# Latent attention: the squares of the memory on GpSimd in place of ScalarE

## Chip, cores and metric

One core of a Trainium2 chip. The metric is the device time of one execution in microseconds, the median of several runs. The engines are named TensorE (PE, with its weight loads PEld), VectorE (DVE), ScalarE (ACT), GpSimd (POOL) and SyncE (SP, which issues the DMAs).

## The reference, cut to what matters

The program is two networks of two layers each, on 512 positions of width 1024, in fp32. The second network's layers have a mixer of four branches, one of them a latent attention (`mla`), and then a cross attention to a memory of 256 rows, whose rows are normalised first:

```
def rms_norm_2(x, g):
    y = xf * lax.rsqrt(jnp.mean(xf * xf, axis=-1, keepdims=True) + EPS)
    return (y * g).astype(x.dtype)

for l in range(DEPTH):
    ...
    y_d = mla(ud, cos, sin, ...)          # 4 heads, softmax(q k) v, no mask
    ...
    x = x + cat @ w_out[l]
    hq = rms_norm_2(x, g_xq[l])
    mn = rms_norm_2(mem, g_mem[l])        # mem: 256 rows of width 1024
    q = (hq @ x_wq[l])...
    kv = (mn @ x_wkv[l])...
```

What is concerned here is `xf * xf` for `mem`: the squares of the memory and their sum over the 1024 features.

## The kernel before, in words

Activations lie transposed: features on the 128 partitions, positions along the free dimension. The memory is 8 parts (`KC` = 8) of 128 features by 256 rows. Each part c needs four operations, all in class `Prep`: `high` (L509, ScalarE: the part times its gain, rounded), `square` (L515, ScalarE), `low` (L519, VectorE: what the rounding left) and `add` (L526, VectorE: the running sum of squares, from part 1 on). Part 0's square goes straight into the sum; the others go by turns into two buffers, so that square c from part 3 on waits for addition c - 2. The products of high and low parts with weights come in the next stage.

This work is done inside the stage of the latent attention, `second_attention`, once in each of the two layers. The softmax part is `attention_work`, here with one map per unit. A unit n is one head and one block of 128 queries against 512 keys; there are 16 units, in the order of heads 0 and 1 in turn and then 2 and 3. Each engine has its own program, in which the order of the instructions is written out by hand; engines meet only at semaphores. For unit n:

- TensorE makes the scores (L704), in pairs of units.
- VectorE takes the row maximum (L802) and scales it (L805).
- ScalarE takes the exponential with its row sum (L766).
- VectorE takes the reciprocal of the row sum (L815).
- GpSimd scales the exponentials to probabilities (L840).
- TensorE transposes them (L713); ScalarE copies the transpose out of PSUM (L775), four steps behind.
- After each pair of heads TensorE multiplies with the values (L719) and ScalarE copies the result (L784).

Within step n VectorE has this order: maximum and scale of unit n; then, from step 3 on, `low` of part n - 3 and, from step 4 on, `add` of part n - 3; then the reciprocal of unit n - 1. ScalarE has: exponential of unit n; copy of transpose n - 4; then, in steps 2 to 9, `high` and `square` of part n - 2; in steps 10, 12 and 14 the `high` part of a weight tile (L356). GpSimd has: scaling of unit n; after units 12 and 14 the `low` part of a weight tile (L365). The memory's 1 MB is loaded by one DMA at the start of the stage. A barrier of all engines ends the stage.

Of the kernel before, what the change touches and what calls it, by code (L numbers as in the profile page):

```python
# [18 lines left out]
ALU = mybir.AluOpType  # L19
# [7 lines left out]
KC = D // P  # L27
# [360 lines left out]
class Norms:  # L388
# [56 lines left out]
    def low(self, eng, m):  # L445

        n_, o, hl = self.splits[m]
        eng.wait_ge(self.sem("norm_high"), m + 1)
        eng.tensor_tensor(hl[1], o, hl[0].bitcast(F32), ALU.subtract).then_inc(self.sem(f"norm_low_{m % 2}"), 1)
# [47 lines left out]
class Prep:  # L497
# [13 lines left out]
    def square(self, act, c):  # L511
        if c >= 3:
            act.wait_ge(self.sig("added"), c - 2)
        out = self.squares[c % 2] if c else self.acc
        act.activation(out, self.xs[c], ACT.Square).then_inc(self.sig("square"), 1)  # L515

    def low(self, dve, c):
        dve.wait_ge(self.sig("high"), c + 1)
# [59 lines left out]
def build(nc, x_in, w1, small1, const_in, p_in, w2, small2, masks_in, mem_in, pos_in, out):  # L578
    sem = Semaphores(nc)
# [266 lines left out]
    def attention(weights, prefetch, work, before=None):  # L846

        run_pe, run_act, run_dve, run_pool = work
        with nc.Block() as block:
            @block.sync  # L850
            def _(sp):
                if before:
                    before(sp)
                weights.load(sp, prefetch)

            @block.tensor
            def _(pe):
                run_pe(pe)

            @block.scalar  # L860
            def _(act):
                run_act(act)

            @block.vector
            def _(dve):
                run_dve(dve)

            @block.gpsimd
            def _(pool):
                run_pool(pool)  # L870
        sem.stage_end()
# [1408 lines left out]
    def memory_prep():  # L2280

        def half(slot, c):
            return S[:, slot + c // 2, (c % 2) * MEM:(c % 2) * MEM + MEM]

        parts = [tuple(R[first + c // 2][:, (c % 2) * MEM:(c % 2) * MEM + MEM] for first in (MEM_HIGH, MEM_LOW)) for c in range(KC)]
        return Prep(sem, "mem", [half(MEM_RAW, c) for c in range(KC)], [s2("g_mem", c) for c in range(KC)], parts,
                    S[:, MEM_SQ, 0:MEM], [half(MEM_SQ + 1, c) for c in range(2)])

    def second_attention(layer, weights, memory):

        base = weights.used

        def before(sp):
            sp.dma_start(S[:, MEM_RAW:MEM_RAW + 4, :].rearrange("p a (b n) -> p (a b) n", b=2), mem_in).then_inc(sem("load_mem"), 16)

        def side_act(act, step):
            if step == 2:
                act.wait_ge(sem("load_mem"), 16)
            if 2 <= step < 2 + KC:
                memory.high(act, step - 2)  # L2300
                memory.square(act, step - 2)
            if step in (10, 12, 14):
                weights.split_high(act, base + step // 2 - 4)

        def side_dve(dve, step, place):
            if place == "scores" and 3 <= step < 3 + KC:
                memory.low(dve, step - 3)
                if step >= 4:
                    memory.add(dve, step - 3)

        def side_pool(pool, n):
            if n in (12, 14):
                weights.split_low(pool, base + n // 2 - 5)

        attention(weights, base + 3, attention_work(
            4, 1, 96 ** -0.5, lambda h, m, i: S[0:96, MQ + h, i * P:i * P + P], lambda h, m, L: S[0:96, MK + h, 0:L],
            lambda i: SEQ, None, lambda h, j: S[:, MV + j // 2, (j % 2) * 256 + 64 * h:(j % 2) * 256 + 64 * h + 64], 64,
            lambda h: S[64 * (h % 2):64 * (h % 2) + 64, Y + 6 + h // 2, :], NT, False,
            side_act=side_act, side_dve=side_dve, side_pool=side_pool,
            query_col=lambda h, i: col[:, QUERY_R + 4 * h + i:QUERY_R + 4 * h + i + 1]), before)  # L2320

# [326 lines left out]
    for layer in range(DEPTH):  # L2648
        second_mixer(layer, weights, lead)
        memory = memory_prep()  # L2650
# [49 lines left out]
```

## Time and profile before

| | us |
|---|---|
| median of 3 runs | 3479.12 |
| lowest and highest | 3471.82, 3483.51 |
| the profiled execution | 3473.41 |
| its span, first to last instruction | 3471.6 |

The mean granted clock of TensorE was 0.951 of full speed. Of the page's groups, these touch the change:

| group | count | mean ns of one |
|---|---|---|
| L509 ScalarE, 128x512 and 128x256 | 80 | 683 |
| L840 GpSimd, one input, 128x512 | 48 | 692 |
| L365 GpSimd, two inputs, 128x1024 | 482 | 2432 |
| L519 VectorE, two inputs, 128x256 | 16 | 485 |
| L526 VectorE, two inputs, 128x256 | 14 | 419 |
| L802 VectorE, maximum over 512, from PSUM | 32 | 678 |

Times of instructions overlap a little: the next one on an engine may be recorded as starting before the one ahead of it has ended, so that what a step costs is read from start to start. The stage of the first layer lies at about 2063 to 2109 us of the span, that of the second at about 2900 to 2949.

### The profile page before, as it was taken

How to read it: one execution, taken by the hardware profiler on the slowest of the kernel's cores; microseconds unless marked ns; L12 is line 12 of the kernel's file. 1: busy time of each engine (PE TensorE's matmuls, PEld its weight loads, DVE VectorE, ACT ScalarE, POOL GpSimd, SP SyncE). 2: the span in 40 equal slices, each digit the busy share in tenths (PEclk: the TensorE clock that was granted, in tenths of full speed). 3: DMA queues.
4: the chain of work that ended last, by engine and by line, in shares of the span. 5: the costliest groups of instructions: out<-in, count | busy, mean ns of one | idle time of the engine just before them, and what ended most of it. 6: DMA issues, size and time to landing. Idle time of an engine off the chain costs nothing. (4 is left out here: it accounts for less than half of the span.)

```text
span 3471.6 us, 39165 instructions
## 1 busy us (share of the span) xinstructions
PE 3182.2 (92%) x14620; PEld 2475.1 (71%) x14620; DVE 1679.7 (48%) x2524; ACT 1434.4 (41%) x2281; POOL 1576.5 (45%) x870
## 2 busy tenths in 40 slices
PE   7978999999998799999999968899999985979999
PEld 6655688878776567887878736578877862758887
DVE  2673347731358533775245884433313785443320
ACT  4826533333384564333343444432223354352221
POOL 4623545544564355554555332344445432234443
PEclk8989999999899999999999978999999997889999
DMA  3211233333221122333322101123333200213333
GB/s 113 61 55 42 68 93 97 97 97 103 76 61 61 35 62 93 98 97 95 108 82 90 50 12 44 61 85 97 98 96 98 68 25 20 72 48 98 96 98 103
DMA packets 73740, 265.09 MB, mean 76 GB/s; under 512 B 8656, under 2 KB 9168, under 8 KB 73168
## 3 DMA queue, kind: packets, MB, share of 16 engines
q1 hardware_dynamic: 73552, 262.59, 24.6%
q8 instruction: 117, 1.92, 0.2%
q14 instruction: 71, 0.58, 0.1%
HBM read 260.46 MB, written 2.10 MB: 76 GB/s over the span
## 5 line engine op out<-in xcount | busy, mean ns | idle before, releaser
L365 POOL TENSOR_TENSOR low<-raw,high 128x1024 fp32r<-128x1024 f32 x482 | 1171.1, 2432 | 1289.2 <-ACT high L356 1269.3
L380 PE MATMUL bank<-slot_r,low 128*128 128x512 f32 (+2 forms) x3636 | 1434.5, 395 | 0.0
L381 PE MATMUL bank<-slot_r,high 128*128 128x512 f32 (+2 forms) x3636 | 1431.9, 394 | 0.0
L379 PE MATMUL bank<-slot_r,high 128*128 128x512 f32 (+1 forms) x3316 | 1337.6, 403 | 75.0 <-POOL low L365 30.8
L356 ACT ACTIVATE high<-raw 128x1024 fp32r<-128x1024 f32 x482 | 506.7, 1054 | 821.3 <-PE bank L381 761.0
L379 PEld LDWEIGHTS bank<-slot_r,high 128*128 128x128 f32 x3316 | 635.0, 192 | 260.1 <-issue 69.6
L380 PEld LDWEIGHTS bank<-slot_r,low 128*128 128x128 f32 (+1 forms) x3636 | 696.6, 192 | 149.0 <-issue 9.4
L381 PEld LDWEIGHTS bank<-slot_r,high 128*128 128x128 f32 (+1 forms) x3636 | 695.5, 191 | 149.4
L1583 DVE SCALAR_TENSOR_TENSOR tmp<-padded,small,tmp 128x512 f32<-128x512 f32 x176 | 210.0, 1251 | 0.0
L840 POOL TENSOR_SCALAR tmp<-tmp,stat 128x512 f32<-128x512 f32 (+3 forms) x128 | 71.5, 559 | 193.0 <-DVE stat L815 169.2
L509 ACT ACTIVATE slot_r<-slots,small 128x512 fp32r<-128x512 f32 (+1 forms) x80 | 54.7, 683 | 207.8 <-DVE slots L1591 73.4
L704 PE MATMUL bank<-slots 64*128 64x256 f32 (+4 forms) x384 | 96.3, 510 | 44.5 <-PEq L326 40.7
L2629 DVE TENSOR_TENSOR tmp<-bank,rs 128x512 f32<-128x512 f32 x44 | 30.4, 692 | 207.3 <-PE bank L381 196.3
L713 PE MATMUL bank<-const,tmp 128*128 128x128 f32 x432 | 74.6, 292 | 59.7 <-DVE tmp L823 25.8
L1574 DVE TENSOR_TENSOR padded<-bank,rs 128x512 f32<-128x512 f32 x88 | 60.4, 687 | 138.7 <-PE bank L381 126.4
L2063 DVE SCALAR_TENSOR_TENSOR slots<-padded,small,slots 128x512 f32<-128x512 f32 x128 | 122.1, 1010 | 0.0
L379 PE MATMUL bank<-pt_r,high 128*128 128x512 f32 x256 | 104.7, 409 | 17.2 <-POOL low L365 17.2
L713 PEld LDWEIGHTS bank<-const,tmp 128*128 128x128 f32 x432 | 52.4, 147 | 91.4 <-issue 39.2
L2523 ACT ACTIVATE tmp<-tmp 128x512 f32<-128x512 f32 x44 | 27.8, 633 | 211.6 <-DVE tmp L2629 211.6
L2639 DVE TENSOR_TENSOR tmp<-bank,rs 128x512 f32<-128x512 f32 x16 | 11.1, 692 | 211.1 <-PE bank L381 211.1
L775 ACT ACTIVATE PT<-bank 128x256 f32<-128x256 f32 (+3 forms) x160 | 72.0, 455 | 96.2 <-PE bank L719 49.2
L766 ACT ACTIVATE tmp<-tmp,stat 128x128 f32<-128x128 f32 (+3 forms) x128 | 71.0, 555 | 97.2 <-DVE stat L799 96.6
(310 smaller groups left out, 3584.1 us busy)
## 6 DMA issues: line engine op xcount, KB each, us to landing
raw<-w SPq DMA_DIRECT2D x482, 512.0 KB, 3.6
slots<-x_in SPq DMA_DIRECT2D x4, 512.0 KB, 6.6
slots<-mem_in SPq DMA_DIRECT2D x2, 1024.0 KB, 5.0
out<-slots SPq DMA_DIRECT2D x8, 256.0 KB, 4.8
const<-const_in SPq DMA_DIRECT2D x1, 1073.5 KB, 10.8
padded<-p_in SPq DMA_DIRECT2D x2, 512.0 KB, 5.5
tmp<-masks_in SPq DMA_DIRECT2D x1, 512.0 KB, 11.5
small<-small SPq DMA_DIRECT2D x2, 231.5 KB, 2.7
```

Source lines behind the costliest of these rows:

```text
L356: act.activation(self.high[:, t % PARTS, :], self.raw[:, t % RING, :], ACT.Copy).then_inc(self.sem("tile_high"), 1)
L365: pool.tensor_tensor(self.low[:, t % PARTS, :], self.raw[:, t % RING, :], self.high[:, t % PARTS, :].bitcast(F32), ALU.subtract).then_inc( ...
L379: pe.matmul(acc, lhs[0], rhs[1], start=first, stop=False)
L380: pe.matmul(acc, lhs[1], rhs[0], start=False, stop=False)
L381: return pe.matmul(acc, lhs[0], rhs[0], start=False, stop=last)
L704: pe.matmul(banks[s % 4][:, 0:width(i)], q(h, m, i), k(h, m, width(i)), start=True, stop=True).then_inc(sem("scored"), 1)
L713: mm = pe.transpose(banks[4 + n % 2][:, j * P:j * P + P], prob(n)[:, j * P:j * P + P], cst("ident"))
L766: act.activation(tmp[:, E + s % 4, 0:width(i)], src, ACT.Exp, scale=by, bias=most, accum_out=stat[:, 2, s:s + 1]).then_inc(sem("exp_done"), 1)
L775: act.activation(PT[:, h % 2, 0:b, i * P:i * P + P], banks[4 + n % 2][:, 0:width(i)].rearrange("p (b t) -> p b t", b=b), ACT.Copy).then_in ...
L840: pool.tensor_scalar(prob(n), tmp[:, E + s % 4, 0:width(i)], stat[:, 3, s:s + 1], 1.0, ALU.mult, ALU.mult).then_inc(sem("prob_ready"), 1)
L1583: dve.scalar_tensor_tensor(o, padded_t[:, s % 4, 15 - tap:15 - tap + SEQ], s1("conv_w", (2 - tap) * 2 * FC + ch), o, ALU.mult, ALU.add).th ...
L2063: ins = dve.scalar_tensor_tensor(o, src, s2(w, 2 * j + c), o, ALU.mult, ALU.add)
```

## The change

The eight squares of the memory are taken from ScalarE's side work and given to GpSimd as a product of the part with itself. Square c is issued by GpSimd behind the scaling of unit c + 1 (on ScalarE it was in step c + 2). GpSimd gets a wait for the memory's load ahead of the first. The waits for `added` and the signal `square` are as before, and so are the additions on VectorE.

```
+    def square_pool(self, pool, c):
+        if c >= 3:
+            pool.wait_ge(self.sig("added"), c - 2)
+        out = self.squares[c % 2] if c else self.acc
+        pool.tensor_tensor(out, self.xs[c], self.xs[c], ALU.mult).then_inc(self.sig("square"), 1)
...
         def side_act(act, step):
             if step == 2:
                 act.wait_ge(sem("load_mem"), 16)
             if 2 <= step < 2 + KC:
                 memory.high(act, step - 2)
-                memory.square(act, step - 2)
...
         def side_pool(pool, n):
+            if n == 1:
+                pool.wait_ge(sem("load_mem"), 16)
+            if 1 <= n < 1 + KC:
+                memory.square_pool(pool, n - 1)
             if n in (12, 14):
                 weights.split_low(pool, base + n // 2 - 5)
```

## Rows read from the trace of the kernel before

**Rows 1.** The page, part 1: busy us, share of the span, instructions.
```profile
PE 3182.2 (92%) x14620; PEld 2475.1 (71%) x14620; DVE 1679.7 (48%) x2524; ACT 1434.4 (41%) x2281; POOL 1576.5 (45%) x870
```

**Rows 2.** Windows: length, busy us of PE, PEld, DVE, ACT, POOL; clock, DMA share, GB/s.
```profile
2063.00:2070.00 7.00, 6.82 (x10) 2.98 (x11) 3.16 (x9) 3.37 (x6) 0.91 (x2) 0.58 0.45 150
2070.00:2088.00 18.00, 13.01 (x57) 7.10 (x56) 15.36 (x46) 18.00 (x46) 7.09 (x11) 1.00 0.01 1
2088.00:2110.00 22.00, 14.37 (x64) 6.76 (x64) 2.67 (x10) 11.96 (x24) 8.14 (x8) 0.92 0.08 24
```

**Rows 3.** Timeline, ScalarE, one step: start, us, engine, line, operation, operands [idle before].
```profile
2076.46 0.78 ACT L766 ACTIVATE tmp<-bank,stat,col 128x512 f32<-128x512 f32 x1
...
2077.69 0.52 ACT L509 ACTIVATE slot_r<-slots,small 128x256 fp32r<-128x256 f32 x1
...
2078.09 0.43 ACT L515 ACTIVATE slots<-slots 128x256 f32<-128x256 f32 x1
...
2078.40 0.79 ACT L766 ACTIVATE tmp<-bank,stat,col 128x512 f32<-128x512 f32 x1
```

**Rows 4.** Timeline, VectorE and GpSimd, the same step.
```profile
2077.04 0.16 DVE L815 RECIPROCAL stat<-stat 128x1 f32<-128x1 f32 x1
2077.11 0.67 DVE L802 TENSOR_REDUCE stat<-bank 128x1 f32<-128x512 f32 x1
...
2077.29 0.69 POOL L840 TENSOR_SCALAR tmp<-tmp,stat 128x512 f32<-128x512 f32 x1 [1.26 <-DVE stat L815]
...
2077.82 0.21 DVE L805 TENSOR_SCALAR stat<-stat,col 128x1 f32<-128x1 f32 x1
...
2078.24 0.48 DVE L519 SCALAR_TENSOR_TENSOR slot_r<-slots,small,slot_r 128x256 fp32r<-128x256 f32 x1 [0.21 <-ACT slot_r L509]
...
2078.65 0.42 DVE L526 TENSOR_TENSOR slots<-slots 128x256 f32<-128x256 f32 x1
2078.98 0.16 DVE L815 RECIPROCAL stat<-stat 128x1 f32<-128x1 f32 x1
```

**Rows 5.** Timeline, reciprocals of units 2 and 8 and what follows, both layers.
```profile
2071.35 0.16 DVE L815 RECIPROCAL stat<-stat 128x1 f32<-128x1 f32 x1
...
2082.88 0.16 DVE L815 RECIPROCAL stat<-stat 128x1 f32<-128x1 f32 x1
...
2083.66 0.21 DVE L805 TENSOR_SCALAR stat<-stat,col 128x1 f32<-128x1 f32 x1
...
2084.21 0.82 ACT L766 ACTIVATE tmp<-bank,stat,col 128x512 f32<-128x512 f32 x1
...
2908.24 0.16 DVE L815 RECIPROCAL stat<-stat 128x1 f32<-128x1 f32 x1
...
2919.76 0.16 DVE L815 RECIPROCAL stat<-stat 128x1 f32<-128x1 f32 x1
```

**Rows 6.** Groups by shape, GpSimd: operands, count | busy us, mean ns | idle before.
```profile
L840 POOL TENSOR_SCALAR tmp<-tmp,stat 128x256 f32<-128x256 f32 x48 | 23.0, 478 | 78.0 <-DVE stat L815 63.9 <-PE bank L713 13.4
L2236 POOL TENSOR_TENSOR slots<-slots 128x2048 f32<-128x2048 f32 x2 | 9.2, 4590 | 0.0
...
L2272 POOL TENSOR_TENSOR slots<-slots 128x512 f32<-128x512 f32 x4 | 5.0, 1262 | 30.0 <-ACT slots L2034 30.0
```

**Rows 7.** Timeline, another attention stage: VectorE products with and without GpSimd beside them.
```profile
245.61 0.35 DVE L823 SCALAR_TENSOR_TENSOR tmp<-tmp,stat 128x128 f32<-128x128 f32 x1 [0.51 <-POOL tmp L835]
...
251.14 0.37 POOL L835 TENSOR_SCALAR tmp<-tmp,stat 128x128 f32<-128x128 f32 x1 [5.57 <-DVE stat L818]
251.48 2.34 POOL L365 TENSOR_TENSOR low<-raw,high 128x1024 fp32r<-128x1024 f32 x1
251.54 2.42 DVE L823 SCALAR_TENSOR_TENSOR tmp<-tmp,stat 128x128 f32<-128x128 f32 x1 [0.50 <-POOL tmp L835]
```

**Rows 8.** Timeline, TensorE: the last product with the values, both layers.
```profile
2103.49 3.65 PE L719 MATMUL bank<-PT,slots 128*64 128x512 f32 x16 [0.69 <-ACT PT L775]
...
2940.38 6.45 PE L719 MATMUL bank<-PT,slots 128*64 128x512 f32 x16 [0.69 <-ACT PT L775]
```

## The prediction

> **What bounds the kernel now.** I read the page's busy shares first: TensorE is busy for 92% of the span, so only work that TensorE waits for can move the time [rows 1]. Then the table of windows over the first of the two latent-attention stages, which is where the change lies. From 2070 to 2088 us ScalarE is busy for all of the 18.00 us, VectorE for 15.36, TensorE for 13.01, GpSimd for 7.09 [rows 2]. Those are the attention's steps in which the memory's parts are made beside the softmax; here ScalarE leads and TensorE follows. Last the timeline of one step, engine by engine. On ScalarE one step goes from an exponential at 2076.46 to the next at 2078.40, 1.94 us, with nothing idle between, and the square stands last in it, from 2078.09, 0.31 us ahead of the next exponential [rows 3]. On VectorE the same step runs from the reciprocal at 2077.04 to that at 2078.98, also 1.94; of it 0.21 us is idle time ahead of the `low` product, put down to ScalarE's `high` [rows 4]. So ScalarE sets 1.94, and VectorE alone would take about 1.94 - 0.21 = 1.73.
>
> **What is removed.** Eight squares per layer leave ScalarE. Each gives back 0.31 us of its start-to-start time, and ScalarE's step could be 1.94 - 0.31 = 1.63. VectorE's 1.73 then caps the gain at 0.21 us per step.
>
> **What is added.** Eight products of 128x256 by GpSimd per layer. No row shows one. The nearest rows are the same operation on 128x512 at 1262 ns and on 128x2048 at 4590 ns: (4590 - 1262) / 1536 = 2.167 ns per element, and 256 elements fewer than 512 give 1262 - 555 = 707 ns [rows 6]. Bounds: 0.48 us, which the one-input operation takes on 128x256, and 1.26 us, if a size under 512 saved nothing. I take 0.71, since the line through two rows of the same operation gives it. GpSimd has the room: scaling 0.69 [rows 4] plus 0.71 is 1.40 of a step of 1.94. The wait for the memory's load costs nothing: it stands at n = 1, behind the second scaling, while ScalarE's `high` at step 2 needs the same load at about the same time. The wait for `added` is met a step earlier by VectorE's own order.
>
> **The new loop.** What matters is who waits for the product. VectorE's addition of part c at step c+3 needs square c. Before, ScalarE had made that at step c+2, well ahead. Now square c stands behind the scaling of unit c+1 on GpSimd, which waits for the reciprocal of unit c+1, and that is VectorE's last operation of step c+2. So VectorE's reciprocal starts a chain (scaling, square, addition) that ends in VectorE's next reciprocal, and the chain is the step. Its pieces, start to start:
> - reciprocal to scaling: 2077.04 to 2077.29, 0.25 us [rows 4]
> - scaling to the next GpSimd operation: another scaling took 0.37 us and the next operation began 0.34 after it, 0.03 less; so 0.69 - 0.03 = 0.66 [rows 4, 7]
> - the square: 0.71
> - from the square's end to the addition: below
> - addition to reciprocal: 2078.65 to 2078.98, 0.33 [rows 4].
>
> **The fourth piece.** By VectorE's order `low` starts at 78.24 - 77.04 = 1.20 after the reciprocal, or 0.99 without the idle 0.21 [rows 4]; the square runs from 0.91 to 1.62. They overlap, and both read SBUF twice. The rows show what such a pair does. A VectorE product of 128x128 took 0.35 us by itself; the one started at 251.54, 0.06 us behind a GpSimd subtraction of 2.34, took 2.42 and ended at 253.96, 0.14 after GpSimd's end of 253.82 [rows 7]. It was held until GpSimd ended, with 0.35 - 0.14 = 0.21 of its time hidden under the hold. So `low` behaves as if it began 0.21 before the square's end, and the addition follows 0.41 after `low` [rows 4]: 0.20 behind the square's end. The step is 0.25 + 0.66 + 0.71 + 0.20 + 0.33 = 2.15 us.
>
> The Trainium skill (SBUF — State Buffer, section "SBUF: two separate sides") calls the port pair that VectorE and GpSimd share an exclusive lock, taken for the whole instruction, with the loser fully blocked. Read to the letter, `low` would start only at the square's end, 0.21 later than the row has it, and the step would be 2.36; the held product of rows 7 speaks for the shorter figure, and I keep to it.
>
> **The sum.** From the reciprocal of unit 2 (2071.35) to that of unit 8 (2082.88) are six steps, 11.53 us [rows 5]. Now 6 x 2.15 = 12.90. What is handed on is exponential 10. It needs the scale computed at 2083.66, 0.78 after reciprocal 8, and could start about 0.24 later (0.21 for that operation, some 0.03 as between ScalarE's `high`, over at 78.21, and `low` at 78.24), at 2083.90. ScalarE started it at 2084.21 [rows 3 to 5]. These 0.31 us of slack are used up first. Net: 12.90 - 11.53 - 0.31 = +1.06 us. From there ScalarE leads again with the weight tile's `high` part, and the first product of probabilities and values, and with it the rest of the stage, moves by the same 1.06. The second layer has 2908.24 to 2919.76 for the same six steps, 11.52 [rows 5], so it pays the same. Two layers: +2.1 us. The stage behind begins behind a barrier, so nothing hides it there, and nothing else changes. The profiled execution took 3473.4 us (span 3471.6): 3475.5 for its like. The median of the runs shown is 3479.1, 5.7 above it; I forecast 3479.1 + 2.1, rounded 3481. The runs of the kernel before lie 11.7 us apart, so a difference of under 0.3% (10.4 us) cannot be told from none.
>
> **Rivals.** All use net = 6 x step - 11.84 per layer.
> - *No hold.* If `low` and the square pass each other, the addition waits for the square alone, 0.03 behind its end: step 1.98, +0.04 per layer, +0.1 us in all. For it: both instructions are short. Against it: rows 7.
> - *The gain arrives.* If the product takes near 0.48 and nothing is held, VectorE's 1.73 is the step: -1.46 per layer, -2.9 us. Against it: the two rows of the same operation.
> - *A dear product*, 1.26 us: step 2.70, +4.36 per layer, +8.7 us, and nearly visible.
> - *The hold to the letter*, 2.36: +2.32 per layer, +4.6 us.
> - *The clock, slower than before.* The granted clock is 1.00 from 2070 to 2088, and 0.58, mostly the 1.2 GHz level, ahead of it [rows 2]. The sixteen matmuls of probabilities and values at the stage's end took 3.65 us in the first layer and 6.45 in the second [rows 8]: the last part of the stage is already given at either level, 2.8 us apart. If the longer steps made the chip withhold the full clock from the whole stage, TensorE's 13.01 and 14.37 us would become 1.77 times that (6.45 / 3.65), 23.0 and 25.4, more than the 18 and 22 us of the two windows: +5.0 and +3.4, 8.4 per layer, 16.9 for both, with +2.1 a total of +19. It decides from one whole layer on (8.4 + 2.1 = 10.5). For it: with steps a tenth longer TensorE does its work with more gaps. Against it: from 2088 to 2110 it had gaps too, 14.37 us busy of 22, and was granted 0.92.
> - *No relief at all*, because ScalarE was not the bound: then the idle 0.21 ahead of `low` would not be there.
>
> **How the numbers follow.** Hold as in rows 7: 45 in 100; to the letter or a dear product: 20; no hold: 15; gain arrives: 10; clock: 5; a gain over 0.3%, for which I find no mechanism beyond the clock at the stage's end and the spread of the runs: 5. The first four groups are all within 0.3%, save for a few of each 100 in which a dear product (+8.7) meets a clock that falls badly. So: faster 0.05, same 0.85, slower 0.10. The range: costs from -2.9 to +8.7, and the clock at the end of the stage worth 2.8 in a layer either way, around 3479.1: 3470 to 3490, which the spread of the runs (-7.3, +4.4) about fills.
>
> **What would show it.** Right: additions on VectorE that wait for GpSimd or come late; `low` at 0.7 us or more in place of 0.48, ending some 0.27 us behind the square; reciprocals 2.15 us apart; ScalarE idle ahead of its exponentials, some 2.15 - 1.63 = 0.5 us a step; the product near 0.71; both stages about 1 us longer. Wrong: a step under 1.9 (gain arrives), `low` still at 0.48 with a step near 1.98 (no hold), a granted clock under 0.9 between the stage's 7th and 25th us (clock), or any change of more than 3 us elsewhere than in these two stages and the clock behind them.

## The result, and the profile after

| | before, us | changed, us |
|---|---|---|
| median of 20 runs each | 3477.26 | 3486.26 |
| lowest and highest | 3471.14, 3483.51 | 3478.71, 3490.47 |
| profiled execution | 3473.41 | 3485.88 |
| its span | 3471.6 | 3484.1 |

The ratio is 1.0024, with a 95% interval of 1.0018 to 1.0031: the changed kernel is 9.0 us slower by the medians. The forecast was +2.1 us, at 3481, in a range of 3470 to 3490. The prediction took a difference under 0.3% for one that cannot be told from none; over 20 runs each, this one of 0.24% is clear.

The page of the changed kernel, part 1, answers to [rows 1]:

```profile
span 3484.1 us, 39165 instructions
## 1 busy us (share of the span) xinstructions
PE 3193.7 (92%) x14620; PEld 2483.3 (71%) x14620; DVE 1683.5 (48%) x2524; ACT 1431.5 (41%) x2265; POOL 1585.6 (46%) x886
```

Sixteen instructions went from ScalarE to GpSimd. GpSimd has 9.1 us more, VectorE, which got no instruction, has 3.8 us more, and TensorE, whose instructions are the same too, has 11.5 us more.

One step of the changed kernel, from the timeline of all three engines (start, us, engine, line, operation, operands, idle before). It answers to [rows 3, 4]:

```profile
2075.65 0.15 DVE L821 RECIPROCAL stat<-stat 128x1 f32<-128x1 f32 x1
2075.72 0.67 DVE L808 TENSOR_REDUCE stat<-bank 128x1 f32<-128x512 f32 x1
...
2075.90 0.69 POOL L846 TENSOR_SCALAR tmp<-tmp,stat 128x512 f32<-128x512 f32 x1 [0.79 <-DVE stat L821]
2076.43 0.21 DVE L811 TENSOR_SCALAR stat<-stat,col 128x1 f32<-128x1 f32 x1
2076.56 0.90 DVE L525 SCALAR_TENSOR_TENSOR slot_r<-slots,small,slot_r 128x256 fp32r<-128x256 f32 x1
2076.56 0.61 POOL L521 TENSOR_TENSOR slots<-slots 128x256 f32<-128x256 f32 x1
2076.67 0.78 ACT L772 ACTIVATE tmp<-bank,stat,col 128x512 f32<-128x512 f32 x1 [0.31 <-DVE stat L811]
...
2077.37 0.41 DVE L532 TENSOR_TENSOR slots<-slots 128x256 f32<-128x256 f32 x1
...
2077.71 0.15 DVE L821 RECIPROCAL stat<-stat 128x1 f32<-128x1 f32 x1
```

The reader is to see that `low` (L525) and the square (L521) start at the same time, that `low` takes 0.90 us in place of 0.48, and that the addition (L532) follows 0.20 us behind the square's end (2077.17). The step is 2077.71 - 2075.65 = 2.06 us. ScalarE, which led before, now sits idle for 0.31 us ahead of the exponential (the prediction had some 0.5). The same by shape, over both stages (count, busy us, mean ns, idle before):

```profile
L525 DVE SCALAR_TENSOR_TENSOR slot_r<-slots,small,slot_r 128x256 fp32r<-128x256 f32 x16 | 13.5, 843 | 0.9 <-ACT slot_r L509 0.9
...
L532 DVE TENSOR_TENSOR slots<-slots 128x256 f32<-128x256 f32 x14 | 5.8, 412 | 0.0
```

```profile
L521 POOL TENSOR_TENSOR slots<-slots 128x256 f32<-128x256 f32 x16 | 9.8, 612 | 0.0
```

`low` went from 485 to 843 ns, the addition did not change. The 843 is a mean of two kinds: part 0, which starts only 0.10 us ahead of the square's end, still takes 485 ns, and the seven others of a layer 895.

**Where the 12.5 us of the two profiled executions lie.** This table is worked out from the timelines and from the granted clock in the two traces. Each stage of latent attention starts with the memory's DMA; the "stage" goes to the table load of the next one (some 4 us into it), the "tail" from there to the first maximum of the cross attention, "cross" to its last maximum, "behind" to ScalarE's `high` part of the 30th weight tile after it. "Low" is the time within it at which TensorE was granted 1.2 GHz.

```
kernel, layer       start   stage  low   tail   low  cross  low  behind  low   total  low
before, first      2063.1   50.61 13.1  104.43 19.9  13.67  0.0  176.83 17.1  345.54 50.1
before, second     2900.3   53.12 19.0  104.39 19.9  13.67  0.0  176.85 17.1  348.02 56.0
changed, first     2065.7   53.33 19.2  106.75 26.5  15.32  6.8  176.61 20.5  352.01 73.0
changed, second    2909.4   52.89 18.8  106.66 26.4  15.29  6.8  176.64 20.5  351.49 72.4
```

The first layer loses 6.47 us, the second 3.47. A further 2.55 us are lost ahead of the first changed stage, 2065.68 against 2063.12, where the two programs are the same; over all the profiles here that start lies anywhere from 2061.1 to 2071.2, so this part is spread. Of the second layer's 3.47 us, the stage itself has none; the tail has 2.27 and the cross attention 1.62. Both stretches lie behind the stage and hold none of the changed instructions. Windows of the changed kernel's second layer in the same four stretches, in the columns of [rows 2]:

```profile
2909.00:2962.00 53.00, 38.69 (x142) 19.93 (x142) 23.37 (x63) 35.14 (x72) 22.64 (x27) 0.82 0.14 42
2962.00:3069.00 107.00, 93.66 (x418) 76.74 (x418) 51.28 (x72) 34.41 (x52) 26.79 (x11) 0.88 0.19 58
3069.00:3084.00 15.00, 13.29 (x58) 6.35 (x54) 9.24 (x43) 10.62 (x40) 6.21 (x13) 0.77 0.01 2
3084.00:3261.00 177.00, 166.36 (x694) 131.93 (x695) 66.18 (x68) 64.76 (x94) 73.15 (x33) 0.94 0.29 86
```

The cross attention's granted clock of 0.77 is the line to look at. So there were two things to explain: the step, and the clock behind the stage.

### The profile page after: what moved, and what is told of

Same layout as the page of the kernel before. It is cut to its first block and busy times, and to the rows that moved or that the text cites. A ratio compares the mean times of both kernels' runs of the same rounds, so it can differ in the third digit from the quotient of the medians.

```text
span 3484.1 us, 39165 instructions
## 1 busy us (share of the span) xinstructions
PE 3193.7 (92%) x14620; PEld 2483.3 (71%) x14620; DVE 1683.5 (48%) x2524; ACT 1431.5 (41%) x2265; POOL 1585.6 (46%) x886
## 6 DMA issues: line engine op xcount, KB each, us to landing
tmp<-masks_in SPq DMA_DIRECT2D x1, 512.0 KB, 11.5
```

## The experiments

A ratio is against the kernel before, run on the same chip, with its 95% interval. It is not the quotient of the two medians, and where single runs lie in two clumps the two can differ; so the medians before are given as well: 3477.84 us for the first four experiments, 3475.69 for the late version and the three delays, 3478.38 for the three repeats. They are edits of the changed kernel, but for the three delays, which are edits of the kernel before.

### One layer alone

```
-                memory.high(act, step - 2)
+                memory.high(act, step - 2)
+                if layer != 0:
+                    memory.square(act, step - 2)
...
-            if 1 <= n < 1 + KC:
+            if layer == 0 and 1 <= n < 1 + KC:
                 memory.square_pool(pool, n - 1)
```

> The squares are on GpSimd in the first layer's stage alone. The changed kernel measured +9.0 us by the medians (ratio 1.0024), while its steps show a direct loss of some 0.5 us per layer (six steps of 2.06 in place of 1.92, less 0.31 of slack). Theory A (the loss is in the steps and in the clock near each stage, layer by layer alike): half of it, +3 to +6 us, with steps of 2.06 us in the first stage and 1.94 in the second. Theory B (the clock's pattern behind the first changed stage): most of it, +7 to +9. Theory C (code or instruction placement, not the steps): no relation to the layer, the trace shows longer idle times that issue ends.

Measured 3476.36 us, ratio 1.0005 (0.9994 to 1.0017). The other layer has the same edit with `layer == 1`:

> The squares are on GpSimd in the second layer's stage alone. Theory A: +3 to +6 us, and this and the kernel with the first layer alone add up to about +9. Theory B: the smaller part, 0 to +3, since only one stage and one tail lie behind the change. The first stage must have steps of 1.94 us, the second of 2.06.

Measured 3477.66 us, ratio 1.0004 (0.9995 to 1.0013). Both steps came as expected: six steps took 12.36 us where the squares were on GpSimd and 11.54 where they were not. Within their intervals, up to +6 and +4.5 us, both fit theory A; theory B, which wanted +7 to +9 from the first layer alone, is out. By the middles of their ratios they add up to some 3 us and not to 9, and by their medians to nothing (1.5 and 0.2 us under the kernel before). So the times alone confirm neither. Theory C, a loss without relation to the layer, isn't borne out by the profile that follows: the layer without the change is as before. What the profile of the second kernel gives is worth more than its median, since it holds a stage with the change and one without. First layer, as before:

```profile
2066.00:2119.00 53.00, 39.31 (x142) 20.14 (x142) 21.09 (x63) 36.85 (x80) 18.08 (x19) 0.82 0.14 42
2119.00:2223.00 104.00, 90.67 (x412) 74.33 (x413) 51.19 (x71) 33.76 (x52) 26.81 (x11) 0.90 0.19 60
2223.00:2237.00 14.00, 11.55 (x62) 5.52 (x61) 9.31 (x43) 11.05 (x40) 6.26 (x13) 1.00 0.00 1
```

Second layer, with the change:

```profile
2906.00:2959.00 53.00, 39.04 (x142) 19.93 (x143) 23.39 (x63) 35.06 (x72) 22.70 (x27) 0.82 0.13 41
2959.00:3066.00 107.00, 93.66 (x417) 76.61 (x417) 51.33 (x72) 34.37 (x52) 26.80 (x11) 0.88 0.19 59
3066.00:3081.00 15.00, 13.26 (x58) 6.39 (x54) 9.16 (x43) 10.59 (x40) 6.26 (x13) 0.77 0.00 1
```

The stages are 53.06 and 53.37 us long, so the change itself costs 0.3. The stretches behind, which run the same instructions, are 104.30 and 106.70 us, and the cross attention 13.67 and 15.35, granted 1.00 and 0.77. In all the second layer takes 352.07 against 347.91.

### The square ahead of the scaling

```
                 else:
+                    if pool_early:
+                        pool_early(pool, n)
                     pool.wait_ge(sem("rsum_ready"), n + 1)
```

`pool_early` holds the two lines that stood in `side_pool`: the wait for the memory's load, and the square of part n - 1.

> Square c is issued by GpSimd ahead of its wait for the reciprocal of unit c+1, so that it is done a step before VectorE adds it: the loop of scaling, square, addition is cut, but the square still runs while VectorE makes low. If the hold of low by the square makes the step: steps stay at 2.06 us, low at 0.9 us, and the time is that of the changed kernel within 2 us. If the wait of the addition makes it: steps of about 1.73 us (VectorE's own work), and the stage is 1 us shorter than before.

Measured 3481.99 us, ratio 1.0018 (1.0008 to 1.0027). The timeline, a step with a square and the step behind the last one:

```profile
2075.76 0.69 POOL L848 TENSOR_SCALAR tmp<-tmp,stat 128x512 f32<-128x512 f32 x1 [0.79 <-DVE stat L821]
...
2076.41 0.90 DVE L525 SCALAR_TENSOR_TENSOR slot_r<-slots,small,slot_r 128x256 fp32r<-128x256 f32 x1
2076.41 0.61 POOL L521 TENSOR_TENSOR slots<-slots 128x256 f32<-128x256 f32 x1
...
2082.59 0.47 DVE L525 SCALAR_TENSOR_TENSOR slot_r<-slots,small,slot_r 128x256 fp32r<-128x256 f32 x1
```

The addition no longer needs the square just made, and the step is 2.06 us all the same (12.37 for six). In the one step of each stage in which `low` has no square beside it, the last, it takes 0.47 and the step 1.63 (14.00 - 12.37). The addition's wait for the square is not what makes the step; the hold of `low` is. The time was expected within 2 us of the changed kernel's; the ratios, 1.0018 and 1.0024, cannot be told apart.

### The square beside the maximum

The same call, placed behind the wait for the reciprocal and ahead of the scaling.

> GpSimd makes the square between its wait for the reciprocal and the scaling, so that the square runs beside VectorE's maximum, which reads PSUM. By the hold theory low is free again (0.48 us) unless the one-input scaling, which now runs beside it, holds it too; then the step is VectorE's own 1.73 us, the stage 1 to 1.5 us shorter than before and 1.5 to 2 us shorter than with the change. If the scaling holds low as a two-input product does, low takes about 0.9 us again and the step is 2.0 us. If only the amount of GpSimd's work matters, the step stays at 2.06.

Measured 3481.47 us, ratio 1.0019 (1.0010 to 1.0028), steps of 2.05 us. The timeline of one:

```profile
2076.39 0.67 DVE L808 TENSOR_REDUCE stat<-bank 128x1 f32<-128x512 f32 x1
...
2076.55 0.62 POOL L521 TENSOR_TENSOR slots<-slots 128x256 f32<-128x256 f32 x1 [0.76 <-DVE stat L821]
...
2077.14 0.70 POOL L848 TENSOR_SCALAR tmp<-tmp,stat 128x512 f32<-128x512 f32 x1
2077.22 0.89 DVE L525 SCALAR_TENSOR_TENSOR slot_r<-slots,small,slot_r 128x256 fp32r<-128x256 f32 x1
```

The square and the maximum, which reads PSUM, pass each other at their usual 0.62 and 0.67 us. Now it is the scaling that stands beside `low`, with one input from SBUF, and it holds `low` just as long: 0.89. This is the second branch of what was expected. The step alone, 2.05, would not tell it from the third, that only the amount of GpSimd's work counts; but GpSimd sat idle for 0.76 us of the step, so its work did not fill it.

### Squares and additions late, all on GpSimd

```
                 memory.low(dve, step - 3)
-                if step >= 4:
-                    memory.add(dve, step - 3)
 
         def side_pool(pool, n):
-            if n == 1:
-                pool.wait_ge(sem("load_mem"), 16)
-            if 1 <= n < 1 + KC:
-                memory.square_pool(pool, n - 1)
             if n in (12, 14):
                 weights.split_low(pool, base + n // 2 - 5)
+            if n == 12:
+                pool.wait_ge(sem("load_mem"), 16)
+            for c in {12: range(0, 3), 15: range(3, KC)}.get(n, ()):
+                memory.square_pool(pool, c)
+                if c >= 1:
+                    memory.add(pool, c)
```

> Squares and additions both on GpSimd, three parts behind the scaling of unit 12 and five behind that of unit 15, where VectorE has no two-input products left; ScalarE and VectorE do neither. By the hold theory low is at 0.48 us again and ScalarE alone sets the step: 1.63 us in place of 1.94, eight steps, so the stage's first half is 1.9 to 2.5 us shorter than before. GpSimd's last part takes 10 x 0.6 = 6 us from the last scaling on, which ends within 0.5 us of the stage's old end. Direct gain 3 to 5 us in the two layers; the clock behind can add or take up to 4 us per layer. If the squares' place didn't matter, the stage would be as long as with the change.

Measured 3472.27 us, ratio 0.9989 (0.9981 to 0.9998). It was run again beside the changed kernel:

> The version with squares and additions late on GpSimd, beside the change on one chip: 2 to 5 us under before and 8 to 14 us under the change. Steps of 1.63 us, stages of 49.9 to 50.4 us.

> The changed kernel itself once more, on the same chip as the two kernels beside it. Clock theory: of its two stages' followers each shows one of two patterns (26 or 20 us of low clock in the 105 us behind the stage, 106.7 or 104.4 us long); the time is +4 to +10 us against before, with single runs in two clumps. If the loss were in the steps alone, the time would be +1 us and the runs in one clump with those of before.

On that chip this version took 3472.96 us, ratio 0.9986 (0.9977 to 0.9995), and the change 3485.29, ratio 1.0023 (1.0013 to 1.0032). It beats both kernels, the one before by 3.4 and 5.4 us by the medians. Six steps take 9.79 us, 1.63 each, with ScalarE leading and every `low` at 0.48. Groups of GpSimd by shape in it, and its first layer's windows:

```profile
L532 POOL TENSOR_TENSOR slots<-slots 128x256 f32<-128x256 f32 x14 | 10.2, 725 | 1.1
L521 POOL TENSOR_TENSOR slots<-slots 128x256 f32<-128x256 f32 x16 | 9.7, 614 | 0.0
```

```profile
2066.00:2117.00 51.00, 39.55 (x151) 20.73 (x152) 18.66 (x56) 34.94 (x73) 27.74 (x34) 0.83 0.15 45
2117.00:2220.00 103.00, 89.96 (x406) 73.54 (x408) 51.18 (x71) 33.84 (x51) 26.78 (x11) 0.89 0.20 60
2220.00:2235.00 15.00, 13.35 (x60) 6.63 (x56) 9.32 (x43) 10.76 (x39) 6.25 (x13) 0.77 0.00 1
```

Its stages are 50.39 and 49.98 us long, some 3 us shorter than the second stage of the kernel before (53.12). Yet the cross attention behind the first has the granted clock of 0.77 and takes 15.18 us, so part of the gain is given back there; so do both in the profile of the repeat (15.17 and 15.11 us), and only the second of this one has 13.68.

### A delay without any of the change

Three edits of the kernel before lengthen the stage with nothing moved to GpSimd. The first pads VectorE's steps:

```
                 c = step - 3
+                x = memory.xs[c][:, 0:P]
+                dve.wait_ge(memory.sig("high"), c + 1)
+                dve.scalar_tensor_tensor(tmp[:, 8 + c // 4, (c % 4) * P:(c % 4) * P + P], x, memory.gain[c], x, ALU.mult, ALU.subtract)
                 memory.low(dve, step - 3)
```

> The kernel before (squares on ScalarE), with one more two-input product of 128x128 on VectorE ahead of each low, into a tile nobody reads: the step gets longer without any work moved to GpSimd. VectorE's own step becomes about 1.66 to 1.73 + 0.28 us, 1.94 to 2.01. If the loss of the change behind the stage is a matter of a small delay and of the clock that is granted after it, a stage 0.2 us or more longer shows the long low-clock pattern behind it (26 us of low clock in the next 105 us, in place of 20) in one stage or both, +3.8 us each. If it needs GpSimd's products, the pattern behind stays that of before and the time is within 1 us of before.

Measured 3477.95 us, ratio 1.0006 (0.9996 to 1.0016). As a delay it failed: VectorE's idle 0.21 us took up the pad, six steps took 11.61 us (11.53 before), and the stages 53.23 and 53.15. It serves as a control: behind both stages stood the pattern of the kernel before, a tail of 104.3 us and a cross attention of 13.67, called the short pattern from here on; the long one is that of the changed kernel, 106.7 and 15.3. The other two put the delay at the stage's very end, on ScalarE:

```
+            if step == 21:
+                act.activation(tmp[:, 8, 0:64], S[:, X, 0:64], ACT.Copy)
```

> The kernel before with one copy of 128x64 by ScalarE at the very end of each of the two stages, some 0.25 us, read by nobody. The direct cost is +0.5 us in all. Clock theory: the stretches behind the stage go over to the other pattern in part of the stages, +3.8 us for each, so the median is 2 to 9 us above before, without one instruction of the change. Rival (the lost time comes from the shape of the steps: GpSimd's products and the hold): within 1 us of before, and no stage shows the long pattern.

> The kernel before with 0.25 us of idle copying at each stage's end, measured in few runs the first time (+10 us). Clock theory: again +5 to +10 us, as much as the change or more, for a direct cost of 0.5 us. If the first measurement was chance: within 2 us of before.

Measured 3486.00 us, ratio 1.0032 (1.0019 to 1.0044), in five runs, and the second time 3485.48, ratio 1.0019 (1.0010 to 1.0028). The added copy and the windows of the first layer, from the first of the two:

```profile
2117.80 0.26 ACT L2305 ACTIVATE tmp<-slots 128x64 f32<-128x64 f32 x1
```

```profile
2070.00:2123.00 53.00, 39.26 (x141) 19.98 (x141) 21.10 (x63) 36.90 (x81) 18.09 (x19) 0.82 0.14 42
2123.00:2230.00 107.00, 93.65 (x417) 76.73 (x418) 51.12 (x71) 34.33 (x52) 26.74 (x11) 0.87 0.19 59
2230.00:2245.00 15.00, 13.51 (x60) 6.56 (x56) 9.15 (x42) 10.61 (x38) 6.26 (x13) 0.77 0.00 1
```

A copy of 0.26 us, which nobody reads, makes the stage 53.34 to 53.46 us long, and all four stages of the two profiles have the long pattern behind them. That is a loss of the size of the changed kernel's (ratios 1.0024 and 1.0023, against 1.0032 and 1.0019 here), without one of its instructions. The third:

```
+                act.activation(tmp[:, 8, :], S[:, X, :], ACT.Copy)
+                act.activation(tmp[:, 9, :], S[:, X, :], ACT.Copy)
```

> As the one before, with two copies of 128x512, some 1.2 us per stage: direct cost +2.4 us. If the clock's pattern goes by how much the stage is delayed, a delay of another size need not give the same pattern as the small one: the time may be anything from +2.4 us to +10. If the change's loss were a steady cost per delayed microsecond, this kernel would lose four to five times as much as the small delay.

Measured 3479.50 us, ratio 1.0018 (1.0009 to 1.0026), on the chip of the first small delay. The stretches behind its first stage:

```profile
2121.00:2228.00 107.00, 93.86 (x416) 76.63 (x415) 51.75 (x74) 34.31 (x51) 26.77 (x11) 0.87 0.19 57
2228.00:2242.00 14.00, 10.99 (x56) 5.14 (x56) 9.44 (x45) 11.09 (x41) 6.74 (x14) 1.00 0.00 1
```

Four to five times the delay did not cost four to five times as much: 3.8 us by the medians, against 10.3 and 7.1. Whether it cost less than the small one the times leave open, since the intervals meet; its profile is of one of its two longest executions (3486.05). In both layers of that profile the tail is long again (106.67 us), but the cross attention has its full clock, 13.67 us. Stage, tail and cross attention together take 3.4 and 3.5 us more than in the second layer before, against 4.2 and 4.3 with the small delay. So the loss is no cost per microsecond of delay.

## Why the prediction was right, and where it was short

The time lies in the forecast's range, but 9.0 us is not 2.1: the part on the steps was right, and most of the loss came from another place.

**What leads.** Right: ScalarE led by 1.94 us per step, and without its squares, and with nothing held, the step is 1.63. The late version shows it, and so does the one free step of the version ahead of the scaling, in which VectorE still adds: VectorE's own step, put at 1.73, is no longer than 1.63.

**The product.** Taken at 707 ns; measured 612. The line through the two rows of [rows 6] was right for what it was made from: the addition on GpSimd, two different tiles of 128x256, takes 725 ns. The product of a tile with itself takes 113 less. The two rows behind the line are products of two different tiles, so the likely reason is that both inputs are one tile; a product of two tiles of 128x256 was not run.

**The hold.** Right in kind and size. `low` ends at 2077.46, 0.29 behind the square's end (0.27 predicted), and the addition begins 0.20 behind it, as worked out from [rows 7]. The rival "no hold" (step 1.98 with the product at 707 ns, 1.88 with it at 612, `low` at 0.48) is out, and so is the hold to the letter (2.36 and 2.26): the step was 2.06, which is 2.15 less the 0.1 us of the product's error. The text laid the step on the loop of scaling, square and addition, because the addition needs the square. The version with the square ahead of the scaling shows that this need doesn't matter: whichever GpSimd instruction stands beside `low` holds it, and with it the addition and the next reciprocal.

**The sum for the stage.** Six steps took 12.35 and 12.34 us, and +0.82 less the 0.31 of slack is +0.51 (predicted +1.06): exponential 10 comes 21.28 us after the stage's start (2086.96 - 2065.68) against 20.77 in the second layer of the kernel before (2921.09 - 2900.32). The first layer before had it at 21.09, because the full clock came back later in that stage (below). Half of the 0.51 is left at the stage's end, +0.2 to +0.3 us against 53.12. The last product with the values shows why. It answers to the second line of [rows 8]:

```profile
2106.19 6.21 PE L725 MATMUL bank<-PT,slots 128*64 128x512 f32 x16 [0.69 <-ACT PT L781]
```

It starts 40.51 us into its stage against 40.06 there, 0.45 later, but takes 6.21 us in place of 6.45: in both stages the full clock came back 45.7 us after the start, so less of the product lay under the low one.

**The step that fell short: "nothing else changes".** This was the assumption behind the +2.1, and it is false. The direct cost is about 0.5 us for both layers, of the 9.9 us that the two layers lose in the profiles; the rest is the clock behind and at the end of the stages. In the profiles of all kernels here, six stages had their old work (two of before, one each of the two kernels with one layer, two padded): all six had the short pattern behind, 104.3 to 104.4 and 13.7 us. Ten stages had the change or a variant with the same step. Behind seven of them stood the long pattern, 106.6 to 106.8 and 15.3 us, about +4 us in all. The other three, all first layers, had the short one, but were 53.94 to 53.97 us long where the kernel before had 50.61 in the first layer: +3.3 us, and 19.8 us of low clock in place of 13.1. The small delay, with four of four in the long pattern, shows that the delay is enough and the squares are not needed.

Which of the two places pays goes with how the stage begins. These windows are the first 10 us of a stage; first the two of the kernel before, then the first stage of the kernel with the first layer alone (53.95 us long, short pattern behind) and that of the kernel with the second alone (old work, 53.07 us):

```profile
2063.12:2073.12 10.00, 9.94 (x23) 4.86 (x24) 5.83 (x16) 6.49 (x14) 2.07 (x3) 0.71 0.31 105
2900.32:2910.32 10.00, 9.95 (x24) 4.70 (x24) 6.04 (x18) 6.80 (x16) 2.10 (x4) 0.76 0.29 106
```

```profile
2062.43:2072.43 10.00, 9.95 (x23) 4.87 (x24) 5.87 (x16) 6.18 (x13) 3.24 (x5) 0.72 0.28 105
```

```profile
2066.17:2076.17 10.00, 9.94 (x24) 4.68 (x24) 6.07 (x18) 6.84 (x16) 2.15 (x4) 0.77 0.31 105
```

In the stage of 50.61 us and in the three of 53.94 to 53.97 the full clock came back 5.6 to 5.7 us after the start (0.71 and 0.72), in the twelve other stages of these two groups 4.2 to 4.9 us after it (0.76 and 0.77). Set against the unchanged stage that begins most like it, each of the ten paid 3.3 to 4.3 us over stage, tail and cross attention, in the one place or the other, for a quarter of a microsecond of its own. But the late beginning without the change was seen once only. Against 53.1 us, the other unchanged stages, the three paid no more than 0.9, and the changed kernel's first layer, +6.5 against that one stage, would be +4.0 against the second layer before.

The rival on the clock was priced at +19 us for a full clock withheld from the whole stage, and that didn't occur: over the steps with squares, 7 to 25 us into the changed kernel's first stage, the granted clock was 1.00.

```profile
2072.61:2090.61 18.00, 12.42 (x54) 6.71 (x53) 17.09 (x45) 15.85 (x38) 11.24 (x19) 1.00 0.01 1
```

The clock's share in the forecast was the 2.8 us between the two lines of [rows 8], taken as equally likely either way and for the stage's end alone. Its size per layer was near, its place was not, and it was not symmetrical: all six stages with the old work lay on the good side, with the short pattern behind them. That the time fell in the range is therefore luck in part. The range reached up to 3490 through the price of a dear product (+8.7), which did not come, and through this width; a loss by the long pattern was in no term.

**What stays open.** The kernels with one layer each lost 1.7 and 1.4 us by their ratios, the change 8; the loss per stage that the profiles show would give each of them about 4. Their intervals allow it, but their single runs lie in clumps (seven of 3475 to 3477, one of 3481 and four of 3486 to 3488 for the first), of which one profile shows one. It was not settled how often each pattern comes in the runs without a profile, so that the 9 us between the medians are not accounted for run by run. Nor is it shown why so small a delay turns the clock's pattern: the runs show that it does. It was not tried either to let the change keep its place and end the stage at another moment.

## What to carry to other kernels

Before work is moved to GpSimd, look at what VectorE does at the same moment. Here VectorE's product with two SBUF inputs waited for the end of the GpSimd instruction beside it, even of one with a single input, while the maximum, which reads PSUM, did not. Put such work where VectorE has only PSUM reads or nothing. And where TensorE's clock falls and rises in and behind a stage, as it does here, a quarter of a microsecond more in the stage can cost some 4 us further on; a direct sum needs that as a width, and a small measured difference needs a kernel with a bare delay beside it before it is put down to the change.

## What the runs showed of the hardware

- A GpSimd product of a 128x256 tile with itself took 612 ns, an addition of two different tiles 725 ns.
- A one-input GpSimd scaling (0.70 us) held a two-input VectorE product as a two-input one did: 0.89 and 0.90 us in place of 0.48. The held product ended 0.27 and 0.29 us behind the GpSimd instruction. VectorE's maximum from PSUM stayed at 0.67 beside either.
- An idle copy of 0.26 us at the end of each of the two stages cost 7 and 10 us by the medians; two copies, some 1.2 us, cost 4.
- TensorE was granted 1.2 GHz for 20 or 26 of the same stretch's 105 us, with the same instructions in it.
